# The closing stage of a two-block model: gate/up products in seven block products, gated values through DRAM, squares summed on VectorE

**Profile.** One profiled execution on the slowest core, in us unless ns is written; L12 is line 12 of the kernel. 1 busy time (PEld: TensorE's weight loads), 2 busy tenths in 40 slices (PEclk: granted clock), 3 DMA queues, 4 the chain that ended last, 5 costly groups with the idle time before them and its releaser, 6 DMA issues. The chain is left out here.

```text
span 5019.4 us, 88161 instructions
## 1 busy us (share of the span) xinstructions
PE 4646.2 (93%) x38024; PEld 3587.0 (71%) x38024; DVE 2745.3 (55%) x3740; ACT 1100.6 (22%) x1515; POOL 776.2 (15%) x684
## 2 busy tenths in 40 slices
PE   9997999999888999889968899999979989999999
PEld 7776888999766766645547777765545567888887
DVE  5777544444446688577975683333653334442432
ACT  2443222222313232111112211112222222100000
POOL 0000432111001065000001020012010000340430
PEclk9998999999899999999989999999999999999999
DMA  3444221221221334522221252246130024113113
GB/s 132 158 160 159 85 70 39 68 66 64 68 103 58 107 141 144 216 89 103 84 98 63 88 178 80 88 134 162 39 68 5 9 104 136 51 42 117 52 54 98
DMA packets 221469, 474.65 MB, mean 95 GB/s; under 512 B 34859, under 2 KB 101484, under 8 KB 220572
## 3 DMA queue, kind: packets, MB, share of 16 engines
q1 hardware_dynamic: 176396, 338.19, 21.1%
q0 software_dynamic: 33392, 117.54, 6.9%
q10 hardware_dynamic: 11296, 13.27, 0.7%
HBM read 328.28 MB, written 138.16 MB: 93 GB/s over the span
## 5 line engine op out<-in xcount | busy, mean ns | idle before, releaser
L5150 PE MATMUL tail_product<-tail_x_hi,tail_w_hi 128*128 128x512 f32 x832 | 329.4, 396 | 12.3 <-DVE tail_x_lo L184 10.8
L5150 PE MATMUL tail_product<-tail_x_lo,tail_w_hi 128*128 128x512 f32 x832 | 325.2, 391 | 0.0
L5150 PE MATMUL tail_product<-tail_x_hi,tail_w_lo 128*128 128x512 f32 x832 | 324.6, 390 | 0.0
L3814 PE MATMUL win_product<-kept_hn_hi,win_w_hi 128*128 128x512 f32 x560 | 231.4, 413 | 13.8 <-DVE kept_hn_lo L3975 6.3
L1817 PE MATMUL front_product<-kept_x_hi,front_w_hi 128*128 128x512 f32 x544 | 220.5, 405 | 10.2 <-DVE kept_x_lo L184 10.0
L3814 PE MATMUL win_product<-kept_hn_hi,win_w_lo 128*128 128x512 f32 x560 | 221.6, 396 | 0.0
L3814 PE MATMUL win_product<-kept_hn_lo,win_w_hi 128*128 128x512 f32 x560 | 221.5, 396 | 0.0
L2848 PE MATMUL oproj_product<-kept_mix_hi,oproj_w_hi 128*128 128x512 f32 x512 | 206.2, 403 | 8.6 <-DVE kept_mix_lo L184 8.6
L1817 PE MATMUL front_product<-kept_x_hi,front_w_lo 128*128 128x512 f32 x544 | 213.3, 392 | 0.0
L1817 PE MATMUL front_product<-kept_x_lo,front_w_hi 128*128 128x512 f32 x544 | 212.8, 391 | 0.0
L2848 PE MATMUL oproj_product<-kept_mix_hi,oproj_w_lo 128*128 128x512 f32 x512 | 201.4, 393 | 0.0
(11 more groups left out here) (760 smaller groups left out, 11062.7 us busy)
## 6 DMA issues: line engine op xcount, KB each, us to landing
s_decayed<-front_ring SPq DMA_DIRECT2D x96, 256.0 KB, 4.1
tail_w<-in_w_gu SPq DMA_DIRECT2D x44, 512.0 KB, 3.2
second_raw<-in_w_in SPq DMA_DIRECT2D x35, 512.0 KB, 3.9
front_w<-in_even_w SPq DMA_DIRECT2D x34, 512.0 KB, 3.8
s_pm<-kept_begun SPq DMA_DIRECT2D x64, 256.0 KB, 2.0
kept_hn_hi_plain<-s_pm SPq DMA_DIRECT2D x16, 1024.0 KB, 9.9
win_cq_hi_plain<-in_ada_w POOLq DMA_DIRECT2D x16, 1024.0 KB, 5.4
oproj_ring<-in_odd_w POOLq DMA_DIRECT2D x30, 512.0 KB, 3.8
```

Of the source, the lines that this page charges most:

```text
L3814: mm = pe.matmul(pp[:, u, h, :], l, b, start=(k == 0 and m == 0), stop=(k == depth(s) - 1 and m == 2))
L5150: mm = pe.matmul(pp[:, s % 2, h_, :], l, b, start=(k == 0 and m == 0), stop=(k == deep(s) - 1 and m == 2))
```

**Timings so far.**

| what | value |
|---|---|
| median of three runs | 5027.1 us |
| the profiled execution | 5021.17 us, span 5019.4 us |
| granted TensorE clock over the span (1.0 is full) | 0.962 |
| busy TensorE / VectorE / ScalarE / GpSimd | 93% / 55% / 22% / 15% |
| first product matmul of this stage | 4091.1 us into the span |
| first evacuation of a `gu` slot | 4296.4 us |
| last evacuation of a `dn` slot | 5013.7 us |

**Task.**

```python
        # ... two attention branches, mixed into `mix`
        x = x + gt1 * (mix @ w_out[l])
        h2 = rms_norm_2(x, norm2_gain[l]) * (1.0 + sc2) + sh2
        x = x + gt2 * ((jax.nn.silu(h2 @ ffn_w_gate[l]) * (h2 @ ffn_w_up[l])) @ ffn_w_down[l])
```

**Modification.** The first two gate/up pairs stay four slots of 48 matmuls. The other 20 pairs are made as one 2x2 block product each: gate and up tile by the two halves of the 1024 channels (left), the two channel halves by the two token halves (right). Seven products of blocks stand in place of eight; each is 4 k-tiles by 3 parts, 12 matmuls of 128x512. VectorE makes four sums of left blocks per pair (`combine_w`) and, once, four sums of right blocks per channel tile (`combine_x2`), for which x2 is read back from DRAM. ScalarE now makes the upper parts of these blocks, and takes three copies of PSUM banks per pair (`snap`); VectorE makes the lower parts and four additions or scalings per pair. The gated tiles are stored to a DRAM tensor `ff`. The down projection is one pass of 22 steps for each half of the output channels: a step loads 256 KB of weights and one 512 KB tile of `ff`, splits both, and runs 24 matmuls into all eight PSUM banks. ScalarE still squares; VectorE adds the squares, and TensorE sums over channels once, in the first `gu` slot, in place of eight times.

```diff
-    for part in range(2):
-        SLOTS += [("gu", 22 * part + n) for n in range(22)] + [("dn", 8 * part + n) for n in range(8)]
+    SLOTS = [("mg", n) for n in range(16)] + [("wo", n) for n in range(8)] + [("gu", n) for n in range(4)]
...
+    NF, PAIRS, STEPS, FK = 22, 20, 44, 22
+    FIRST = NF - PAIRS
+    PLACE = (0, 1, 4, 5, 6, 2, 3)
+    BEFORE = 7 * PAIRS
...
+                def load_down_f(j):
+                    m = j % FK
+                    if j < 2:
+                        sp.wait_ge(l_lower, BEFORE)
+                    else:
+                        sp.wait_ge(down_f_lower, j - 1)
...
+                    sp.dma_start(f_raw(j), rows(ff, P * m).rearrange("p (h t) -> p h t", h=2)).then_inc(down_f_in[j % 2], 16)
...
# TensorE
-                        if k == 4 and kind == "wo" and n >= 1:
-                            sum_squares(n - 1)
-                        if k == 2 and (kind, n) == ("gu", 0):
-                            sum_squares(7)
+                        if k == 5 and (kind, n) == ("gu", 0):
+                            sum_squares()
...
+                for i in range(PAIRS):
+                    u = i % 2
+                    bank_x, bank_y, bank_q = pp[:, u, 0, :], pp[:, u, 1, :], pm[:, u, :]
+                    for o, (bank, fresh) in enumerate(((bank_x, True), (bank_y, True), (bank_x, False), (bank_q, True), (bank_x, False),
+                                                       (bank_q, False), (bank_x, False))):
+                        pe.wait_ge(l_lower, 7 * i + o + 1)
+                        if o == 0 and i < 2:
+                            pe.wait_ge(evac, NS - 1 + i)
+                            pe.wait_ge(inv, 1)
+                        elif o == 0:
+                            pe.wait_ge(taken, 4 * (i - 1))
+                        elif o == 2:
+                            pe.wait_ge(snapped, 3 * i + 1)
+                        elif o == 4:
+                            pe.wait_ge(snapped, 3 * i + 2)
+                        elif o == 5:
+                            pe.wait_ge(snapped, 3 * i + 3)
+                        elif o == 6:
+                            pe.wait_ge(taken, 4 * i + 2)
+                        for k in range(4):
+                            if i == 0 and o in (2, 3, 4, 6):
+                                pe.wait_ge(t_lower, 4 * k + 4)
...
+                            for m, (l, b) in enumerate(pairs):
+                                mm = pe.matmul(bank, l, b, start=(fresh and k == 0 and m == 0), stop=(k == 3 and m == 2),
+                                               skip_group_check=True)
+                        mm.then_inc(block_prod, 1)
+                        if o in (0, 3):
+                            shift(2 * (FIRST + i) + o // 3)
+
+                for j in range(STEPS):
+                    pe.wait_ge(l_lower, BEFORE + j + 1)
+                    pe.wait_ge(down_f_lower, j + 1)
+                    for n in range(4):
...
+                        for h_ in range(2):
...
+                                mm = pe.matmul(down_ps[n][h_], l, b, start=(j % FK == 0 and m == 0), stop=(j % FK == FK - 1 and m == 2))
...
# ScalarE, each pair
+                    snap(s1, pp[:, u, 0, :], i, 0, 1)
+                    upper_left(nxt)
+                    upper_left(nxt + 1)
...
+                    snap(u2, pp[:, u, 0, :], i, 2, 3)
+                    upper_left(nxt + 2)
+                    snap(q1[:, :], pm[:, u, :], i, 3, 2)
+                    upper_left(nxt + 3)
+                    upper_left(nxt + 4)
...
+                    upper_left(nxt + 5)
...
+                    act.activation(ya[:, 0, :], ya[:, 0, :], ACT.Silu, bias=bias[:, 2 * m % 4:2 * m % 4 + 1]).then_inc(silu_done, 1)
...
# VectorE, in the wo slots and the first gu slots
+                            dve.tensor_tensor(sq_sum, sq_sum, sq[:, n % 2, :], ALU.add).then_inc(sq_added, 1)
...
+                            combine_x2(0)
                             dve.wait_ge(root, 2)
                             dve.reciprocal(rinv, side[:, 0, :]).then_inc(inv, 1)
...
+                        combine_x2(n + 1)
+                        if n == 2:
+                            lower_left(0)
+                            lower_left(1)
+                            combine_w(0)
+                            for o in range(2, 5):
+                                lower_left(o)
...
# VectorE, each pair
+                    lower_left(nxt)
...
+                    dve.tensor_tensor(ya[:, 0, 0:H2], s1, bank_y, ALU.add).then_inc(taken, 1)
+                    lower_left(nxt + 1)
...
+                        combine_w(i + 1)
+                    take_shift(2 * m)
+                    lower_left(nxt + 2)
+                    lower_left(nxt + 3)
...
+                    dve.tensor_tensor(up[:, H2:T], bank_x, q1[:, :], ALU.add).then_inc(taken, 1)
+                    take_shift(2 * m + 1)
+                    lower_left(nxt + 4)
...
+                    dve.tensor_tensor(ya[:, 0, H2:T], u2, bank_q, ALU.add).then_inc(taken, 1)
+                    dve.wait_ge(taken, 4 * i + 3)
+                    dve.tensor_tensor(ya[:, 0, :], ya[:, 0, :], rinv, ALU.mult).then_inc(gate_scaled, 1)
+                    dve.tensor_tensor(up[:, H2:T], up[:, H2:T], rinv[:, H2:T], ALU.mult).then_inc(up_high, 1)
+                    lower_left(nxt + 5)
...
+                    dve.tensor_tensor(up[:, 0:H2], bank_x, rinv[:, 0:H2], ALU.mult).then_inc(taken, 1)
...
+                    dve.scalar_tensor_tensor(up, up, bias[:, (2 * m + 1) % 4:(2 * m + 1) % 4 + 1], ya[:, 0, :],
+                                             ALU.add, ALU.mult).then_inc(ff_made, 1)
...
+                        lower_left(nxt + 6)
```

More of the change, by code:

```diff
@@ L5013, in _, with closing @@
                         beside(n)
[L5016 to L5026 removed]
+def closing(nc, tag, o_mla, o_nsa, merge, h, x2, ff, out, a, c, mod):
+    SLOTS = [("mg", n) for n in range(16)] + [("wo", n) for n in range(8)] + [("gu", n) for n in range(4)]
     NS = len(SLOTS)
@@ L5040, in closing @@
+        flat = lambda t: t.rearrange("p h t -> p (h t)")
+        sq = sums.rearrange("p (u h) t -> p u (h t)", u=2)
+        sq_sum = flat(raw[:, 16:24, :])
         rinv = side[:, 1, :]
+        s1, u2 = side[:, 0, 0:H2], side[:, 0, H2:T]
         taps = ya[:, 1, :].rearrange("p (k m) -> p k m", k=8)
+        x2_low = [flat(w_plain[:, 16:24, :]), flat(raw[:, 16:24, :])]
+        x2_high = [flat(w_plain[:, 44:52, :]), flat(raw[:, 24:32, :])]
         pp = st.ps("product", [P, 2, 2, H2])
-        pm, pbias = st.ps("mean", [P, 2, H2]), st.ps("bias_ps", [P, H2])
@@ new lines, in closing @@
+        down_f_in, x2_in, f_last = (st.sem2(n) for n in ("down_f_in", "x2_in", "f_last"))
+        down_w_in = [st.sem(f"down_w_in{n}") for n in range(4)]
+        raw_of = lambda s: raw[:, 8 * (s % 2):8 * (s % 2) + deep(s), :]
+        w_of = lambda t, s: t[:, 8 * (s % 2):8 * (s % 2) + deep(s), :]
+        raw_pair = lambda i: raw[:, 16 * (i % 2):16 * (i % 2) + 16, :]
+        l_tile = lambda t, j: t[:, 4 * PLACE[j % 7]:4 * PLACE[j % 7] + 4, :]
+        t_tile = lambda t, op, k: t[:, 2 * op + k // 2, k % 2 * H2:(k % 2 + 1) * H2]
@@ new lines, in closing, with left_raw @@
+        f_tile = lambda t, j: t[:, 2 * (j % 2):2 * (j % 2) + 2, :][:, :, H2:T] if j % 4 < 2 else t[:, 2 * (j % 2):2 * (j % 2) + 2, 0:H2]
+        f_raw = lambda j: sums[:, 2 * (j % 2):2 * (j % 2) + 2, :]
+        raw_down = lambda j: raw[:, 4 * (j % 4):4 * (j % 4) + 4, :]
+        T1, T2, T3, T4 = range(4)
+        def left_raw(i, o):
+            block = raw_pair(i)
+            return (block[:, 0:4, :], block[:, 4:8, :], *(sums[:, n, :].rearrange("p (k m) -> p k m", m=P) for n in (1, 0, 2, 3)),
+                    block[:, 12:16, :])[o]
@@ L5078, in load_side @@
                         src, u = rows(h, P * n), n % 2
[L5079 to L5088, removed]
@@ L5089, in load_side, with load_x2 @@
                     else:
                         return
-                    sp.dma_start(side[:, u, :], src).then_inc(dn_side_in if kind == "dn" else side_in[u], 16)
+                    sp.dma_start(side[:, u, :], src).then_inc(side_in[u], 16)
+                def load_x2(j):
+                    if j == 1:
+                        sp.wait_ge(summed, 1)
+                    if j >= 2:
+                        sp.wait_ge(t_made, 4 * (j - 2) + 4)
+                    for n, dst in ((j, x2_low[j % 2]), (j + 4, x2_high[j % 2])):
+                        sp.wait_ge(x2_stored[n % 2], 16 * (n // 2 + 1))
+                        sp.dma_start(dst, rows(x2, P * n)).then_inc(x2_back[j % 2], 16)
@@ new lines, in load_pair @@
+                def load_pair(i):
+                    n = 2 * (FIRST + i)
+                    for half in range(2):
+                        if i == 0:
+                            sp.wait_ge(lower_done, NS - 1 + half)
+                            sp.wait_ge(tapped, 3 + half)
+                        elif i == 1:
```

(233 more changed lines are left out.)

182 lines of the change are left out of this document (122 added, 60 removed).

**After the run.** The kernel now needs 0.65% more time.

The changed kernel took 5055.3 us (median of four runs, 5054.1 to 5062.8) against 5024.4 us of the kernel before: a ratio of 1.0065, 95% interval 1.0053 to 1.0078. It is slower by 0.65%, about 31 us by the medians.

The account below looks back on a forecast made before the run. The prediction took TensorE, a dense stream of matmuls, to bound this stage. 66.5 us removed less about 7 us added gave 60 us, from 5027 to about 4967 us, range 4953 to 4988.

Parts of the forecast that it names:

- 240 matmuls of 0.227 us go, 54.5 us: In the 20 block-product pairs: each drops from 96 matmuls to 84, taking 54.5 us off TensorE.
- Seven of eight sums of squares go, 11 us: Sums of squares on TensorE: eight become one, about 1.55 us saved for each of seven, 11 us.
- Each wait of TensorE inside a pair has a whole block in between: In the 20 pairs: a whole block, 2.7 us, covers each wait on a copied bank; a pair lasts about 19.5 us.
- The way named for a slower result: In the 20 pairs: ScalarE-to-VectorE handoffs outlast the blocks between, giving back 70 us, about 5030 us; chance of slower 0.04.
- 3 to 8 us of idle at the start: First four slots: combine_x2 adds about 20 us of VectorE work, banks come free late, TensorE idles 3 to 8 us.
- 2 us for the streamed down steps: Down projection: its 1056 matmuls stay, and streaming its steps costs TensorE 2 us.

**Why the prediction failed.**

The main cause of the slowdown is a closed loop in the streamed down projection: 44 steps took 315 us, where their matmuls need 239. With a step's weights issued ahead of the gated tile in the load queue, and nothing else changed, the kernel took 4975.8 us in place of 5055.3; with the gated tile split ahead of the weights on ScalarE and VectorE instead, it took 4974.6 us. In both the 44 steps took 240 us, 5.43 to 5.44 us each. So without the loop the change was worth 48 us against the 5023.8 us of the kernel before in the same series, where 60 were forecast.

Point by point, as the prediction put it:

- *240 matmuls of 0.227 us go, 54.5 us.* Right. In the steady pairs the same addition of VectorE comes back every 19.53 us; the two slots of a pair took 22.3 us before, 11.13 from one shift pass of GpSimd to the next. The first two lines are of before, the others of after:

```profile
4304.30 1.90 POOL L5309 TENSOR_TENSOR tail_ya<-tail_w,tail_cols 128x1024 f32<-128x1024 f32 x1 [6.51 <-PE tail_bias_ps L5123]
...
4315.43 1.90 POOL L5309 TENSOR_TENSOR tail_ya<-tail_w,tail_cols 128x1024 f32<-128x1024 f32 x1 [6.51 <-PE tail_bias_ps L5123]
```

```profile
4500.27 0.69 DVE L5578 TENSOR_TENSOR tail_yb<-tail_product,tail_q 128x512 f32<-128x512 f32 x1 [0.34 <-PE tail_product L5263]
...
4519.81 0.69 DVE L5578 TENSOR_TENSOR tail_yb<-tail_product,tail_q 128x512 f32<-128x512 f32 x1 [0.34 <-PE tail_product L5263]
```

- *Seven of eight sums of squares go, 11 us.* Right: from the stage's first matmul to the first `gu` slot it was 190.6 us before (4091.1 to 4281.7) and 179.2 us after (4101.9 to 4281.1), 11.4 us less. The first matmul of that slot, before and after:

```profile
4281.74 0.39 PE L5150 MATMUL tail_product<-tail_x_hi,tail_w_hi 128*128 128x512 f32 x1
```

```profile
4281.08 0.39 PE L5234 MATMUL tail_product<-tail_x_hi,tail_w_hi 128*128 128x512 f32 x1
```

- *Each wait of TensorE inside a pair has a whole block in between.* Right: steady pairs run at 19.53 us. The way named for a slower result, pairs of 23 us, did not occur; the slower result came from elsewhere. (The 5030 us given for that way is a slip: 70 us on top of 4967 make 5037.)
- *3 to 8 us of idle at the start.* Right place, wrong size: the stretch from the sum of squares to the first pair took 53.5 us where its matmuls need about 39 (162 of 0.227 us, one sum of squares, four shift columns), and the 20 pairs 398.6 us where twenty steady ones need 390.6, 22 us in all. VectorE's passes were counted at 0.63 us each; an addition with two SBUF operands that meets a GpSimd pass took up to 2.39 us. With GpSimd's shift passes of the first four slots cut to 4 columns of 128, on top of the weights issued first, the kernel fell from 4975.8 to 4965.6 us, about half of the 22 us. What makes up the other half, most of it in the first pairs, was not separated.
- *2 us for the streamed down steps.* This is the step that failed: 76 us. The prediction gave no working for the 2 us; it named no wait and no order of loads and splits in these steps. What it left out is how two in-order lists, the queue's and ScalarE's, meet. ScalarE took the weights of step j+6 before the gated tile of step j+3. The queue issued those weights behind the gated tile of step j+4, which waits until the tile of step j+2 is split. So the six steps by which weights seemed to lead were none: each tile waited for weights that had only been asked for when the tile before it was done.

The sum then closes within about 1 us: -11.4 - 54.6 + 22 + 76 = 32 us, against 30.8 us by the stage's lengths.

Rivals for the 76 us fell with the runs. It was not the transfer rate: 125 GB/s in the down steps with the loop, 163 GB/s with the weights issued first and the same bytes. It was not the two buffers of the gated tiles by themselves, since they stayed two; whether a third buffer would also have cut the loop was not tried. The Trainium skill, "Perfetto Trace Analysis", section Optimization Strategy, says that a gap which repeats on the engine that should be saturated can mean too few buffers for the next tile; here such a gap, 24 times 1.8 us, came from an order of issue, and no buffer had to be added.

For the size at the start, the Trainium skill, "SBUF — State Buffer", section Who interferes with whom, has the rule: a VectorE instruction with two SBUF inputs contends with a GpSimd instruction that reads SBUF, the port pair that they share is an exclusive lock, and the order of issue decides which of them blocks. This case's trace agrees: the addition begun 0.13 us after a GpSimd pass of 1.98 us took 2.39 us, until 0.54 us behind the end of that pass, in place of 0.68, and it took 0.73 us when the pass was cut to 4 columns.

**What to carry to other kernels.**

When loads are streamed, write the order of every in-order list side by side (the queue's issues, each engine's passes) and follow one tile round: a lead of several steps in one list can be worth nothing if another list takes a later item first, and the step then costs the whole chain of landing and passes, here 7.2 us against 5.44 of work. Shares of busy time and buffer counts do not show such a loop. A timeline does: here TensorE waited 24 times in 44 steps, ScalarE and VectorE were idle for most of every round, and what ended their waits was each time another member of the loop. When work moves to VectorE, look at what GpSimd does in the same stretch and whether both VectorE operands lie in SBUF.

**What the runs showed of the hardware.**

- A VectorE addition with both operands in SBUF waits out a GpSimd pass: 0.68 us alone, up to 2.39 us behind one. GpSimd's 128x512 additions took 1.31 us on average before the change and 1.63 us after, when VectorE has more passes beside them; no run shows that this is the reason.
- A wait of TensorE can cost more than its length. In the first `gu` slots of the changed kernel, after a wait of 5.4 us, the next matmuls start 0.43 us apart in place of 0.23, the lower of the two clock levels (1.2 GHz in place of 2.4). From 4308.05 to 4311.90 us nine matmuls took 3.85 us in place of 2.04:

```profile
4307.62 0.56 PE L5210 MATMUL tail_bias_ps<-tail_one,tail_ya 128*128 128x1 f32 x2 [5.36 <-DVE tail_bias L5428]
...
4308.62 0.63 PE L5234 MATMUL tail_product<-tail_x_lo,tail_w_hi 128*128 128x512 f32 x1
4309.05 0.63 PE L5234 MATMUL tail_product<-tail_x_hi,tail_w_lo 128*128 128x512 f32 x1
4309.47 0.63 PE L5234 MATMUL tail_product<-tail_x_hi,tail_w_hi 128*128 128x512 f32 x1
```

- In the looped down steps, with 24 waits of 1.8 us on average, the granted clock was 0.95 on average, and 1.00 once the loop was cut. Of the 76 us, 58 are waits (42.6 and 14.6 us, and one of 0.8); the rest, 18 us, is TensorE's own busy time, 257 us in place of 239.
